# Cross attention's query product from the residual scaled by channel, with the inverse norm applied to its results

## The diff under test

The query product takes its activations from the residual multiplied by the channel's gain, without the inverse norm, in two new buffers (`s_high`, `s_low`). ScalarE makes the high part and the square of each tile as soon as the out tile is added; VectorE makes the low part from the residual in one operation and adds the squares of the 8 tiles up in `stdt`. TensorE sums that one tile over the partitions after the first xq tile. The inverse norm, which depends on the token alone, is multiplied into the xq results when VectorE takes them out of PSUM; ScalarE takes none of them.

```diff
--- before.py
+++ after.py
@@ -2213,6 +2213,10 @@
             hsq, hss, hsd, hinv, hspread, y_norm = (
                 sem(f"head_{n}") for n in ("sq", "sum", "std", "inv", "spread", "norm"))
 
+            scaled = c8.enter_context(ExitStack())
+            xparts = [scaled.enter_context(nc.sbuf_tensor(n, [P, KT, NT], F32R)) for n in ("s_high", "s_low")]
+            sq_add, q_std, q_rstd = sem("sq_add"), sem("q_std"), sem("q_rstd")
+
             with nc.Block() as block:
                 @block.sync
                 def _(sp):
@@ -2255,8 +2259,15 @@
                                            hstd[:, HALF * i:HALF * i + HALF], start=True, stop=True)
                         mm.then_inc(hspread, 1)
                     pe_gemm(pe, "out", 8, KT, lambda k: [x[:, k, :] for x in nparts], wparts, 2 * KT)
-                    norm_pe(pe, 2, yT)
-                    pe_gemm(pe, "xq", 4, KT, lambda k: [x[:, k, :] for x in nparts], wparts, 3 * KT)
+
+                    def sum_squares(it):
+                        pe.wait_ge(sq_add, KT - 1)
+                        for i in range(2):
+                            mm = pe.matmul(sums[i][:, 0:HALF], const("ones"), stdt[:, HALF * i:HALF * i + HALF],
+                                           start=True, stop=True)
+                        mm.then_inc(ss_ready, 1)
+
+                    pe_gemm(pe, "xq", 4, KT, lambda k: [x[:, k, :] for x in xparts], wparts, 3 * KT, between=sum_squares)
 
                 @block.scalar
                 def _(act):
@@ -2267,12 +2278,20 @@
                         ins = act.activation(hstd[:, HALF * i:HALF * i + HALF], work[i][0:16, 0:HALF], ACT.Sqrt,
                                              bias=const("eps", 16), scale=1.0 / HD)
                     ins.then_inc(hsd, 1)
-                    norm_act(act, 2, xT, yT, after="out")
-                    norm_root(act, 2)
-                    norm_high(act, 2, yT, nparts)
-                    for n in (0, 2):
-                        output_here(act, "xq", 0, n)
-                        act_copy(act, qx[:, n, :], 0).then_inc(out_taken[0], 1)
+                    act.wait_ge(hinv, 1)
+                    for t in range(KT):
+                        act.wait_ge(out_taken[t % 2], stage["out"][0] // 2 + t // 2 + 1)
+                        if t == 0:
+                            act.wait_ge(y_norm, KT)
+                            act.wait_ge(hspread, KT)
+                        act.activation(xparts[0][:, t, :], xT[:, t, :], ACT.Copy,
+                                       scale=vecT[:, V_XA + t:V_XA + t + 1]).then_inc(x_high, 1)
+                        act.activation(yT[:, t, :] if t else stdt[:, :], xT[:, t, :], ACT.Square).then_inc(sq_ready, 1)
+                    act.wait_ge(ss_ready, 3)
+                    for i in range(2):
+                        ins = act.activation(stdt[:, HALF * i:HALF * i + HALF], sums[i][:, 0:HALF], ACT.Sqrt,
+                                             bias=const("eps"), scale=1.0 / D)
+                    ins.then_inc(q_std, 1)
 
                 @block.vector
                 def _(dve):
@@ -2302,25 +2321,61 @@
                                               nparts[0][:, k - 2, :].bitcast(F32), ALU.subtract).then_inc(x_split, 1)
                     x_cuts[0] += KT
 
-                    def take_out(it, n):
-                        output_here(dve, "out", it, n)
-                        dve_add(dve, tile_of(xT, it, n), n % 2).then_inc(out_taken[n % 2], 1)
-
-                    split_and_take(dve, 2, split_out, take_out)
+                    def take_out(t):
+                        output_here(dve, "out", t // RING, t % RING)
+                        dve_add(dve, xT[:, t, :], t % 2).then_inc(out_taken[t % 2], 1)
+
+                    def scaled_low(t):
+                        dve.wait_ge(x_high, x_cuts[0] + t + 1)
+                        dve.scalar_tensor_tensor(out=xparts[1][:, t, :], in0=xT[:, t, :],
+                                                 scalar=vecT[:, V_XA + t:V_XA + t + 1],
+                                                 in1=xparts[0][:, t, :].bitcast(F32),
+                                                 op0=ALU.mult, op1=ALU.subtract).then_inc(x_split, 1)
+
+                    def add_squares(t):
+                        dve.wait_ge(sq_ready, 2 * KT + t + 1)
+                        if t >= 2:
+                            dve.wait_ge(sq_add, t - 1)
+                        dve.tensor_tensor(stdt[:, :], stdt[:, :], yT[:, t, :], ALU.add).then_inc(sq_add, 1)
 
                     def split_xq(it, u):
                         split_weights(dve, "xq", it, u, wparts)
 
-                    split_first(split_xq)
-                    norm_split(dve, 2, xT, V_XA, yT, nparts)
-
-                    def take_xq(it, n):
-                        if n % 2:
-                            output_here(dve, "xq", it, n)
-                            dve_copy(dve, qx[:, n, :], 1).then_inc(out_taken[1], 1)
-
-                    split_and_take(dve, 1, split_xq, take_xq)
-
+                    for t in range(2, 8):
+                        take_out(t - 2)
+                        split_out(t // RING, t % RING)
+                        if t >= 3:
+                            scaled_low(t - 3)
+                        if t >= 4:
+                            add_squares(t - 3)
+                    take_out(6)
+                    split_xq(0, 0)
+                    for t in (5, 6):
+                        scaled_low(t)
+                        add_squares(t)
+                    take_out(7)
+                    scaled_low(7)
+                    add_squares(7)
+                    x_cuts[0] += KT
+                    split_xq(0, 1)
+
+                    def take_xq(n):
+                        output_here(dve, "xq", 0, n)
+                        for bank_, at in halves(n % 2):
+                            ins = dve.tensor_tensor(qx[:, n, at:at + HALF], bank_, stdt[:, at:at + HALF], ALU.mult)
+                        ins.then_inc(out_taken[n % 2], 1)
+
+                    split_xq(0, 2)
+                    dve.wait_ge(q_std, 1)
+                    dve.reciprocal(stdt[:, :], stdt[:, :]).then_inc(q_rstd, 1)
+                    dve.wait_ge(q_rstd, 1)
+                    take_xq(0)
+                    take_xq(1)
+                    split_xq(0, 3)
+                    take_xq(2)
+                    take_xq(3)
+
+            scaled.close()
 
             with ExitStack() as c9:
                 def t9(name, shape):
```

## The computation

```python
def rms_norm(x, g):
    xf = x.astype(F32)
    y = xf * lax.rsqrt(jnp.mean(xf * xf, axis=-1, keepdims=True) + EPS)
    return (y * g.astype(F32)).astype(x.dtype)

def cross_attend(xn, mkv, p):
    q = (xn @ p['xa_wq']).reshape(B, T, XA_HEADS, XA_HEAD_DIM)
    s = jnp.einsum('bthd,bmhd->bhtm', q, mkv[:, :, 0]).astype(F32) * XA_HEAD_DIM ** -0.5
    ...

def trunk_layer(x, p, ...):
    ...
    x = x + mix_out(ya, yb, yc, p, x.dtype)                        # headwise norm, @ w_out (1024 x 1024)
    x = x + cross_attend(rms_norm(x, p['norm_xa']), mkv, p)        # xa_wq is 1024 x 512
    x = x + hier_moe(rms_norm(x, p['norm_ffn']), p)
```

## The kernel as it stood

| | before |
|---|---|
| time, median of 3 runs (lowest to highest) | 1361.41 us (1355.02 to 1366.66) |
| the profiled execution: time, span of its trace | 1356.04 us, 1354.4 us |
| busy in the span: TensorE, VectorE, ScalarE | 1095.3 us (81%), 568.0 us (42%), 369.1 us (27%) |
| mean granted TensorE clock | 0.877 of full speed |
| 925 to 945 us: busy TensorE, VectorE, ScalarE; granted clock | 20.00, 7.84, 1.98 us of 20; 1.00 |
| 945 to 981 us: the same | 27.05, 19.62, 7.71 us of 36; 0.91 |

### One profiled run, no edit

How to read it: one execution, slowest core, us unless ns; L and a number is a source line. 1 busy time by engine, 2 the same in 40 slices (tenths; PEclk the granted TensorE clock), 3 DMA queues, 4 the chain that set the end, 5 groups by cost and what they waited for, 6 DMA issues and landing times. The chain is left out here.

```text
span 1354.4 us, 24971 instructions
## 1 busy us (share of the span) xinstructions
PE 1095.3 (81%) x8882; PEld 818.4 (60%) x8882; DVE 568.0 (42%) x1612; ACT 369.1 (27%) x841; POOL 222.2 (16%) x361
## 2 busy tenths in 40 slices
PE   5899998267779858998899997699886849998890
PEld 4799998143555547776677874398865833333330
DVE  3733436635547612344434444454543442221125
ACT  2300003441047713343443343201261310000002
POOL 2000000000020052551355424000000010111103
PEclk7899999656669968998999998789897959999995
DMA  7134442530282097676987976212072758999925
GB/s 200 32 82 89 78 131 72 216 82 1 80 283 91 1 214 195 175 209 179 226 221 196 221 193 182 67 47 77 1 248 61 304 185 343 418 419 392 357 84 197
DMA packets 176455, 231.98 MB, mean 171 GB/s; under 512 B 76136, under 2 KB 144728, under 8 KB 166952
## 3 DMA queue, kind: packets, MB, share of 16 engines
q1 hardware_dynamic: 150568, 171.13, 40.3%
q0 software_dynamic: 21664, 57.47, 14.1%
q10 hardware_dynamic: 4128, 2.10, 0.9%
HBM read 239.99 MB, written 30.98 MB: 200 GB/s over the span
## 5 line engine op out<-in xcount | busy, mean ns | idle before, releaser
L1408 POOL DMA_DIRECT2D rawc<-in_cache_nsa_kv x144 | 84.6, 588 | 176.4 <-PE bank L1857 131.0
L2893 PE MATMUL bank<-wgu,memtok 128*64 128x512 f32 x320 | 92.9, 602 | 8.0 <-issue 5.0
L1718 DVE COPY ZTs<-bank 128x512 f32<-128x512 f32 x64 | 44.2, 690 | 102.3 <-PE bank L1783 102.3
L273 PE MATMUL bank<-h_high,w_low 128*128 128x272 f32 x384 | 81.4, 294 | 5.3 <-DVE h_low L389 3.0
L273 PE MATMUL bank<-h_low,w_high 128*128 128x272 f32 x384 | 80.8, 292 | 0.0
L273 PE MATMUL bank<-h_high,w_high 128*128 128x272 f32 x384 | 79.8, 289 | 0.0
L1408 POOL DMA_DIRECT2D ring<-in_cache_nsa_kv x128 | 75.1, 587 | 14.5 <-issue 7.4
L1795 PE MATMUL bank<-ZTs,xT 64*128 64x128 f32 x1024 | 65.0, 281 | 0.9 <-DVE ZTs L1718 0.9
L273 PEld LDWEIGHTS bank<-h_high,w_low 128*128 128x128 f32 x384 | 60.9, 192 | 6.5 <-issue 2.8
L1795 PEld LDWEIGHTS bank<-ZTs,xT 64*128 64x128 f32 x1024 | 61.0, 193 | 4.3 <-issue 4.0
L1795 PEld LDWEIGHTS bank<-ZTs,w1v 64*128 64x128 f32 x1024 | 58.4, 188 | 7.0 <-issue 7.0
(11 more groups left out here) (600 smaller groups left out, 2280.7 us busy)
## 6 DMA issues: line engine op xcount, KB each, us to landing
wdn<-in_exp_w_down SPq DMA_DIRECT2D x32, 1024.0 KB, 19.3
kv<-in_cache_nsa_kv SPq DMA_DIRECT2D x224, 128.0 KB, 3.8
wgu<-in_exp_w_gate SPq DMA_DIRECT2D x20, 1024.0 KB
wgu<-in_exp_w_up SPq DMA_DIRECT2D x20, 1024.0 KB
rawc<-in_cache_nsa_kv POOLq DMA_DIRECT2D x144, 128.0 KB, 3.1
ring<-in_cache_nsa_kv POOLq DMA_DIRECT2D x128, 128.0 KB, 2.9
ring<-in_w_in SPq DMA_DIRECT2D x44, 256.0 KB, 3.7
rows_dram<-zrow POOLq DMA_DIRECT2D x16, 512.0 KB, 14.8
```

The costliest lines, as they stand in the source:

```text
L273: mm = pe.matmul(out, a, c[:, at:at + out.shape[1]], start=start and m == 0, stop=stop and m == 2)
L1408: return eng.dma_start(dst[64 * half:64 * half + 64, :, :, :].rearrange("p a c n -> p a (c n)"), cache[bass.ds(page, 1), :, :, kinds, :].r ...
L1718: copy(ZT[:, :, :, 8 * j:8 * j + 8], z_bank(j)[:, :].rearrange("p (u n c) -> p u c n", u=4, c=16)).then_inc(z_out[who], 1)
L2893: mm = pe.matmul(gemm_big[n % 2][half, :].rearrange("p (m f) -> p m f", m=2), XT[:, n % 2, k, half], w[j][:, :, k, :], start=(k == 0), sto ...
```

## Expected

TensorE was taken to bound the stretch from out product through xq; 6.4 us of sums, 7.5 us of idle and 3.1 us of first tile make 17.0 us, so 1361.4 us becomes 1344 us, range 1337 to 1352 us.

## On the chip

Run time went down by 1.3%.

| | before | after |
|---|---|---|
| time, median of 4 runs (lowest to highest) | 1360.54 us (1355.02 to 1366.66) | 1344.93 us (1342.40 to 1351.69) |
| profiled execution: time, span | 1356.04 us, 1354.4 us | 1342.40 us, 1340.7 us |
| end of the out product to the last take of xq | 42.16 us | 25.15 us |

The ratio after to before is 0.9872, with a 95% interval of 0.984 to 0.9905: faster by 1.28%, 17.4 us of 1360.54 us (12.9 to 21.8 us). It is not the quotient of the two medians in the table, which lie 15.6 us apart (0.9885); the interval holds both.

What follows compares the result with a forecast made beforehand.

Steps and rivals of the forecast that it cites:

- The sums: TensorE's sums of squares behind the out product: 8 tiles shrink to one, 7.3 us to 0.9 us, saving 6.4 us.
- The first query tile: First xq tile, 9.1 us where the following ones take 6.01 us each: it loses its extra 3.1 us.
- Both causes named: For the first xq tile's extra 3.1 us: waits for low parts and a stretch at half the granted clock after the idle.
- The three terms: Savings between out product and last xq take: sums 6.4 us, idle 7.5 us, first tile 3.1 us, together 17.0 us.
- the second working: Four xq tiles at 6.01 us and 0.9 us behind 937.55 us: last take at 962.7 us instead of 979.71 us.
- VectorE's added work: Two operations more per out tile, estimated at 0.8 us each, fitting into a period of 6.01 us.
- the feared slow case: VectorE delays weight splits, TensorE pauses and its clock falls: twelve tiles at 9.1 us add 37 us, about 1381 us.
- The tightest place: Third xq tile needs the first's banks: take ends about 950.2 us, TensorE asks about 950.5 us; missing costs a fraction.
- The later stages: What follows xq, with the expert stage waiting for weights over DMA (21.09 us at a time), should shift as a whole.

## Looking back

### Why the prediction was right

The prediction said 1344 us from 1361.4 us, 17.0 us saved. The median is 1344.93 us; the two medians lie 15.6 us apart, and the ratio 0.9872 makes 17.4 us (12.9 to 21.8 us). That the median came within 1 us of the forecast is closer than the four runs allow, which spread over 9.3 us. The stage itself is the sharper test: from the end of the out product to the last take of the query product the traces show 42.16 us before and 25.15 us after, 17.01 us less.

**The main cause.** Before, TensorE could not begin the query product until its norm was known, and stood idle for 7.48 us while the root, the 3.56 us reciprocal, the normalizing and the split went by. Now the operands need no norm, TensorE goes from one product into the other without a pause, and the reciprocal runs behind the second query tile. With the norm deferred and all eight tiles of squares still summed by TensorE, the stage took 31.58 us: 10.6 of the 17.0 us, the idle time and the shorter first tile.

**The sums, predicted 6.4 us.** They took 7.4 us of TensorE before and hold it up for 0.9 us now; against the kernel with all eight tiles summed the difference in the stage was 6.43 us. This part pays in full only together with the other: with the adds moved to VectorE but the norm still ahead of the product, the stage fell by 3.8 us, the kernel's ratio was 0.9978 (0.9951 to 1.0006), and a new wait of 2.42 us for the last add appeared.

**The first query tile, predicted 3.1 us, from waits and from the lower clock.** From its first matmul to the first work that waits for its result it took 9.14 us before and takes 6.21 us now: 2.9 us. Both causes named were there before, but they overlapped. The granted clock was 0.50, that is 1.2 of 2.4 GHz, for the first 4.7 us, in which TensorE made ten pairs of matmuls that take 0.25 us each at the upper level. Yet the tile needs eight low parts, which came 1.33 us apart, and TensorE, at the upper level again, still waited for the sixth: 6.57 us up to there and 2.57 us for the rest make the 9.14 us. With the smaller sum alone the clock was at half for 3.7 us only, and the tile took 9.14 us all the same. So before, the lower clock added nothing to the waits. It would have taken their place had only the low parts been ready: in a kernel that waits for the reciprocal with every operand there, with idle times of 3.12 us and 4.75 us, the granted clock was 0.50 for 5.90 us, and the tile took 2.6 us more than in the same kernel with the idle times filled by useless matmuls, where it stayed at 1.00. The change removes both, the late operands and the pause. The Trainium skill, page "TensorE: Matmul & The Clock Gate", section "What's actually happening", says that the clock gate has two states, half and full, that the half rate is the default and that activity lifts it; the traces agree on the two levels, since pairs of matmuls stand 0.45 us apart in the stretches at 0.50 and 0.25 us apart in those at 1.00.

**The working.** The three terms add up to the measured stage within 0.1 us because two small errors cancel: the tile's 3.1 us set a 9.14 us that holds the 0.2 us from the last matmul to the work on its result against a 6.01 us that does not, and about as much was missing between the sums and the idle time. The same 0.2 us is unnamed in the second working: four tiles at 6.01 us and 0.9 us behind 937.55 us make 962.5 us, not 962.7 us.

**VectorE's added work, predicted to fit.** Its two added operations took 0.78 and 0.72 us a tile, against 0.8 us estimated. The out tiles followed each other at 6.01 us as before, and VectorE still waited 2.03 us for TensorE ahead of a take, where it had waited 3.37 us. So the feared slow case, splits that come late, did not arise. The tightest place, the banks for the third query tile, came out as predicted: the first take ended at 951.67 us, TensorE asked about half a microsecond later.

**The later stages, predicted to shift as a whole.** They did, to within 3 us. The first expert weights were asked for 16.3 us earlier (1039.0 instead of 1055.3 us), though this execution had reached the changed stage 1.7 us later than the one before. From there to the end it took 301.7 us, against 299.1 us, hence the spans differ by 13.7 us only. Of these 2.6 us, 1.4 us lie in the first expert's first product, which took 9.80 us instead of 8.40 us at a mean granted clock of 0.72 instead of 0.84; 0.9 us lie between the first long wait for weights and the end of the products, where TensorE paused for 3 us twice and resumed at the lower clock. The kernel with all eight tiles summed had the same pattern, 301.9 us with 9.81 us for that product and two such pauses, although it asked for its first expert weights at 1055.3 us like the kernel before: the earlier start is not what brings it. The three other variants took 299.0 to 299.6 us. What does bring it stays open, and the times of the whole kernel cannot tell 17.0 us from the 14.4 us that would be left if it always came.

### What to carry to other kernels

A factor that belongs to the row of the result and not to the summed dimension can be applied after the product; do so where the chain that computes it stands between two stages of the busiest engine, and see first that the engine which takes the results has time for it. Price the gain as the idle time, plus the work on that engine, plus a slow start behind the pause; in that start, waits for operands and a lower clock overlap and are not added up: here either alone cost 2.6 to 2.9 us. Shrinking one link of a serial chain is worth little while the rest of it is still waited for: the same smaller sum brought 6.4 us off the chain and 3.8 us on it.

### What the runs showed of the hardware

- In three traces the stretch at half the granted clock did not grow with the idle time just before it: 5.90 us after 4.75 us of idle time, 4.7 us after 7.48 us, and 3.7 us after 7.48 us in the kernel with the smaller sum alone, whose stretch this is (the first and the last of these had another idle time ahead of their sum, 3.12 us and 2.42 us; in the other the sum followed the out product directly):

```profile
950.60:954.30 3.70, 3.69 (x16) 3.70 (x17) 3.70 (x6) 1.76 (x3) 0.00 (x0) 0.51 0.00 0
```

- Six profiled executions with the same code ahead of the changed stage reached it at 856.2 to 867.4 us. A part's gain is therefore read between two points of the same trace, and the whole's from medians.
